# A transformer kernel's down projection: twelve 2x2 block products formed with seven products of sums

**Profile.** One profiled execution on the slowest core, in us unless ns is written; L12 is line 12 of the kernel. 1 busy time (PEld: TensorE's weight loads), 2 busy tenths in 40 slices (PEclk: granted clock), 3 DMA queues, 4 the chain that ended last, 5 costly groups with the idle time before them and its releaser, 6 DMA issues.

```text
span 1976.0 us, 26589 instructions
## 1 busy us (share of the span) xinstructions
PE 1961.1 (99%) x9658; PEld 1640.6 (83%) x9658; DVE 1166.9 (59%) x1392; ACT 945.2 (48%) x1256; POOL 80.1 (4%) x125
## 2 busy tenths in 40 slices
PE   9999999999999999999999999999999999999999
PEld 7888888887888888888778788888888888888887
DVE  6596655556667564554757986645454444444443
ACT  6365444444564554444655564544444444443343
POOL 4000000001200000000300100000000000000000
PEclk9999999999999999999999999999999999999999
DMA  8664555665765445665555435666666666656664
GB/s 286 197 221 131 161 168 163 194 194 158 252 178 193 141 155 147 196 198 182 167 171 162 147 129 181 194 190 191 191 190 182 190 191 190 188 180 215 204 203 129
DMA packets 204532, 360.67 MB, mean 183 GB/s; under 512 B 13201, under 2 KB 53184, under 8 KB 204176
## 3 DMA queue, kind: packets, MB, share of 16 engines
q1 hardware_dynamic: 199792, 346.15, 56.6%
q0 software_dynamic: 4640, 13.20, 2.3%
HBM read 357.20 MB, written 2.10 MB: 182 GB/s over the span
## 4 chain that ended last, share of the span: by engine, by line
PE 96%; DVE 2%; ACT 1%; issue 0%; DVEq 0%; ACTq 0%; POOL 0%; DMA 0%; POOLq 0%
PE psum L643 26%; PE psum L645 25%; PE psum L644 25%; PE psum L650 5%; PE psum L652 3%; PE psum L1348 1%; PE psum L759 1%; PE psum L1124 1%; PE psum L773 1%; PE psum L748 1%; PE psum L905 1%; DVE wl L608 1%; PE psum L1605 0%; PE psum L667 0%; PE psum L669 0%; PE psum L668 0%
## 5 line engine op out<-in xcount | busy, mean ns | idle before, releaser
L608 DVE TENSOR_TENSOR wl<-raw,wh 128x1024 fp32r<-128x1024 f32 (+1 forms) x655 | 774.1, 1196 | 640.4 <-ACT wh L600 632.7
L600 ACT ACTIVATE wh<-raw 128x1024 fp32r<-128x1024 f32 (+1 forms) x655 | 671.3, 1036 | 810.3 <-PE psum L645 673.4
L643 PE MATMUL psum<-wh,xs 128*128 128x512 f32 (+2 forms) x1584 | 615.5, 389 | 4.6 <-DVE xs L943 3.8
L645 PE MATMUL psum<-wh,xs 128*128 128x512 f32 (+2 forms) x1584 | 608.9, 384 | 0.0
L644 PE MATMUL psum<-wl,xs 128*128 128x512 f32 (+2 forms) x1584 | 608.6, 384 | 0.0
L643 PEld LDWEIGHTS psum<-wh,xs 128*128 128x128 f32 x1584 | 297.6, 188 | 66.4 <-DVE xs L943 6.5
L645 PEld LDWEIGHTS psum<-wh,xs 128*128 128x128 f32 x1584 | 297.5, 188 | 58.6
L644 PEld LDWEIGHTS psum<-wl,xs 128*128 128x128 f32 x1584 | 297.8, 188 | 56.7
L650 PE MATMUL psum<-xs,wh 128*128 128x512 f32 x512 | 181.6, 399 | 1.5 <-DVE wl L608 1.5
L652 PE MATMUL psum<-xs,wl 128*128 128x256 f32 x512 | 143.5, 280 | 0.0
L643 PE MATMUL psum<-wh,mh 128*128 128x512 f32 x360 | 141.6, 393 | 0.0
(11 more groups left out here) (428 smaller groups left out, 1495.7 us busy)
## 6 DMA issues: line engine op xcount, KB each, us to landing
raw<-in_w_in_dram SPq DMA_DIRECT2D x263, 512.0 KB, 4.5
raw<-in_w_out_dram SPq DMA_DIRECT2D x96, 512.0 KB, 3.8
raw<-in_w_gate_dram SPq DMA_DIRECT2D x88, 512.0 KB, 3.6
raw<-in_w_up_dram SPq DMA_DIRECT2D x88, 512.0 KB, 3.7
raw<-in_w_down_dram SPq DMA_DIRECT2D x80, 512.0 KB, 4.1
cmp_raw<-in_cmp_w_dram SPq DMA_DIRECT2D x16, 512.0 KB, 4.4
raw<-in_w_small_dram SPq DMA_DIRECT2D x16, 336.0 KB, 3.1
bias<-in_b_in_dram POOLq DMA_DIRECT2D x18, 256.0 KB, 4.0
```

Source lines behind the costliest of these rows:

```text
L600: act.activation(shaped(wh[:, n % SPLIT_SLOTS], unit)[:, 0:k, 0:unit.n], shaped(buffer, unit)[:, 0:k, 0:unit.n], ACT.Copy).then_inc(hi_don ...
L608: dve.tensor_tensor(out=shaped(wl[:, n % SPLIT_SLOTS], unit)[:, 0:k, 0:unit.n], in0=shaped(buffer, unit)[:, 0:k, 0:unit.n], in1=shaped(wh[ ...
L643: pe.matmul(o, ah_[:, kt, tok], hi_w, start=first, stop=False)
L645: ins = pe.matmul(o, al_[:, kt, tok], hi_w, start=False, stop=last)
```

**Old kernel.**

| | us |
|---|---|
| median of 3 runs | 1977.96 |
| lowest to highest | 1976.55 to 1978.06 |
| profiled execution, own time | 1977.77 |
| profiled execution, span | 1976.0 |
| TensorE products busy in the span | 1961.1 |
| VectorE busy | 1166.9 |
| ScalarE busy | 945.2 |

**Computes.**

```python
D_FF = 5632                       # 44 row tiles of 128
def second_block(x, ...):         # x: 256 tokens x 2048
    ...
    h2 = _rms_norm(x, norm2_g[l])
    x = x + (jax.nn.silu(h2 @ w_gate[l]) * (h2 @ w_up[l])) @ w_down[l]
    return x
```

**Change tried.** Two row tiles, two token blocks and two column groups make a 2x2 by 2x2 block product: eight block products (an "eight" is one unit of half of that) of three TensorE products each. For six pairs of row tiles in each of the two rounds, seven products of sums of blocks are formed (a "seven"). The sums of activations are formed once, in two batches of three pairs, by VectorE, and split by ScalarE and VectorE. The sums of weights are formed by VectorE in the raw buffers. A seven is four units (of 2, 2, 2 and 1 block products), which add into four more PSUM banks (4 to 7) and into banks 0 and 1; VectorE adds banks 4 to 7 to `x` in four pieces between the last units of a round. The two column groups of a round are now done side by side. The core of the diff:

```diff
+SEVEN_PAIRS = (4, 7, 10, 13, 16, 19)
+SEVEN_BATCH = 3
+DOWN_MIDDLE = "CCCSCCSCCSCCSCCSCS"
+EIGHT_FIRST = 2
 LAST_ROWS = 4
...
+class DownPlan:
...
+        eights = [pair for pair in range(20) if pair not in SEVEN_PAIRS]
+        first, middle = eights[:EIGHT_FIRST], iter(eights[EIGHT_FIRST:])
+        sevens = iter(range(len(SEVEN_PAIRS)))
+        for g in range(2):
+            for pair in first:
+                self.eight(g, (2 * pair, 2 * pair + 1), pair == first[0], False)
+        for kind in DOWN_MIDDLE:
+            if kind == "S":
+                self.seven(next(sevens))
+            else:
+                pair = next(middle)
+                for g in range(2):
+                    self.eight(g, (2 * pair, 2 * pair + 1), False, False)
+        self.last_seven_end = max(n for n, unit in enumerate(self.units) if unit.part is not None) + 1
+        self.halves_end = []
+        for g in range(2):
+            for j in range(LAST_ROWS):
+                self.eight(g, (40 + j,), False, j == LAST_ROWS - 1)
+            self.halves_end.append(len(self.units))
...
+    def eight(self, g, kts, first, last):
+        unit = Unit("w_down_2", ((0, GN),), kts, "t", g, "act", FFN_KT, first, last)
+        unit.raw = self.load(g, kts, len(self.units))
+        self.units.append(unit)
+    def seven(self, j):
+        pair, n = SEVEN_PAIRS[j], len(self.units)
+        kts = (2 * pair, 2 * pair + 1)
+        raws = [self.load(0, kts, n + 2), self.load(1, kts, n + 1)]
+        assert raws[0] % 2 == 0
+        for part, raw in enumerate((raws[0], raws[1], raws[0], None)):
+            unit = Unit("w_down_2", ((0, GN),), kts, "s", j, "act", FFN_KT, j == 0, j == len(SEVEN_PAIRS) - 1)
+            unit.part, unit.raw = part, raw
+            self.units.append(unit)
...
+SECOND_SUMS = 25
...
+        def seven_operands(unit):
+            a, b = unit.kts
+            hi, lo = slice(0, P), slice(P, T)
+            def of_sum(which):
+                return sum_high[:, unit.pair, which, :], sum_low[:, unit.pair, which, :]
+            return (((ah[:, a, hi], al[:, a, hi], 4), (ah[:, b, hi], al[:, b, hi], 0)),
+                    (of_sum(2) + (6,), of_sum(3) + (2,)),
+                    (of_sum(0) + (7,), (ah[:, b, lo], al[:, b, lo], 1)),
+                    (of_sum(1) + (5,),))[unit.part]
+        def multiply_seven(place, n, unit):
+            pe = nc.tensor
+            pe.wait_ge(lo_done, RAW_SLOTS + place.units + n + 1)
+            for k, (x_hi, x_lo, bank) in enumerate(seven_operands(unit)):
+                o, hi_w, lo_w = psum[:, bank, :], wh[:, n % SPLIT_SLOTS, k, :], wl[:, n % SPLIT_SLOTS, k, :]
+                first, last = unit.first and bank >= 4, unit.last and bank >= 4
+                pe.matmul(o, x_hi, hi_w, start=first, stop=False)
+                pe.matmul(o, x_hi, lo_w, start=False, stop=False)
+                ins = pe.matmul(o, x_lo, hi_w, start=False, stop=last)
+            ins.then_inc(unit_used, 1)
+        def seven_high(place, i, n, unit):
+            act = nc.scalar
+            if unit.part == 0:
+                return split_high(place, n, unit)
+            act.wait_ge(s("weight_sums"), 2 * seven_number(i, unit) + (2 if unit.part == 2 else 1))
+            if unit.part < 3:
+                return split_high(place, n, unit)
+            act.wait_ge(unit_used, place.units + n + 1)
+            act.activation(wh[:, n % SPLIT_SLOTS, 0, :], raw_more[:, 0, :], ACT.Copy).then_inc(hi_done, 1)
+        def seven_low(place, i, n, unit):
+            dve = nc.vector
+            if unit.part == 3:
+                dve.wait_ge(hi_done, place.units + n + 1)
+                dve.tensor_tensor(out=wl[:, n % SPLIT_SLOTS, 0, :], in0=raw_more[:, 0, :],
+                                  in1=wh[:, n % SPLIT_SLOTS, 0, :].bitcast(F32), op=ALU.subtract).then_inc(lo_done, 1)
+                return
+            split_low(place, n, unit)
+            if unit.part:
+                return
+            k = unit.raw
+            b11, b21, b12, b22 = (1 + 2 * (k % RAW_SLOTS) + j for j in range(4))
+            dve.wait_ge(raw_loaded[k % RAW_SLOTS + 1], 16 * (place.loads[k % RAW_SLOTS + 1] + k // RAW_SLOTS + 1))
+            dve.drain()
+            dve.tensor_tensor(out=raw_more[:, b11, :], in0=raw_more[:, b12, :], in1=raw_more[:, b11, :], op=ALU.subtract)
+            dve.drain()
+            dve.tensor_tensor(out=raw_more[:, 0:b12 + 1:b12, :],
+                              in0=raw_more[:, b22, :].unsqueeze(1).to_broadcast([P, 2, GN]),
+                              in1=raw_more[:, b11:b12 + 1:2, :], op=ALU.subtract)
+            dve.drain().then_inc(s("weight_sums"), 1)
+            dve.tensor_tensor(out=raw_more[:, b21, :], in0=raw_more[:, b21, :], in1=raw_more[:, 0, :],
+                              op=ALU.subtract)
+            dve.drain().then_inc(s("weight_sums"), 1)
...
+            for i in range(2):
                 place = down_place(i)
-                for g in range(2):
-                    for j, unit in enumerate(down_units(g)):
-                        load_unit(sp, place, g * DOWN_UNITS + j, unit, lambda unit, c0, w: rows(unit.weight, 0).rearrange(
-                            "(t p) n -> p t n", p=P)[:, unit.kts[0]:unit.kts[-1] + 1,
-                                                     bass.ds(i * (2 * GN) + g * GN, GN)])
+                for k, (g, kts) in enumerate(DOWN.raws):
+                    before = k - RAW_SLOTS if k < RAW_SLOTS else DOWN.released[k - RAW_SLOTS]
+                    sp.wait_ge(lo_done, RAW_SLOTS + place.units + before + 1)
+                    sp.dma_start(raw[:, k % RAW_SLOTS, 0:len(kts), :],
+                                 down_rows[:, kts[0]:kts[-1] + 1, (2 * i + g) * GN:(2 * i + g + 1) * GN])\
+                        .then_inc(raw_loaded[k % RAW_SLOTS], 16)
...
+                for n, unit in enumerate(DOWN.units[:DOWN_UNITS - LAST_ROWS * i]):
+                    if n == EIGHT_FIRST:
+                        pe.wait_ge(dve_mid_done, (ffn_place(FFN_STEPS) if i == 0 else pl).slots + 1)
+                    if unit.part is None:
+                        multiply(pl, n, unit)
+                    else:
+                        if unit.part == 0:
+                            if i == 0 and unit.pair == 0:
+                                pe.wait_ge(act_mid_done, down_place(0).slots + 1)
+                                pe.wait_ge(dve_mid_done, down_place(0).slots + 1)
+                            if i == 0 and unit.pair % SEVEN_BATCH == 0:
+                                pe.wait_ge(s("sums_low"), unit.pair // SEVEN_BATCH + 1)
+                            if i == 1 and unit.pair == 0:
+                                pe.wait_ge(s("sevens_added"), 1)
+                        multiply_seven(pl, n, unit)
+                    if i == 0 and n == SLOT_UNITS - 1:
+                        pe_stage(ffn_place(FFN_STEPS), 0, turn_act)
+                    if n + 1 == DOWN.halves_end[0]:
+                        pe_stage(pl, 0, nothing)
+                if i == 1:
+                    down_last(pl)
+                pe_stage(pl, 1, nothing)
...
+            def sums_high(batch):
+                part = slice(batch * SEVEN_BATCH, (batch + 1) * SEVEN_BATCH)
+                act.wait_ge(s("sums_formed"), batch + 1)
+                act.activation(sum_high[:, part, :, :], sums[:, part, :, :], ACT.Copy).then_inc(s("sums_high"), 1)
...
+            def form_sums(batch):
+                first, part = SEVEN_PAIRS[batch * SEVEN_BATCH], slice(batch * SEVEN_BATCH, (batch + 1) * SEVEN_BATCH)
+                step = SEVEN_PAIRS[1] - SEVEN_PAIRS[0]
+                chosen = slice(first, first + step * (SEVEN_BATCH - 1) + 1, step)
+                high, low = (a.rearrange("p (k two) t -> p k two t", two=2)[:, chosen, :, :].bitcast(F32)
+                             for a in (ah[:, :, :], al[:, :, :]))
+                tt(act_whole[:, :, :, :], high, low, ALU.add)
+                dve.drain()
+                a11, a21 = act_whole[:, :, 0, 0:P], act_whole[:, :, 0, P:T]
+                a12, a22 = act_whole[:, :, 1, 0:P], act_whole[:, :, 1, P:T]
+                tt(sums[:, part, 0, :], a21, a22, ALU.add)
+                tt(sums[:, part, 2, :], a11, a21, ALU.subtract)
+                dve.drain()
+                tt(sums[:, part, 1, :], sums[:, part, 0, :], a11, ALU.subtract)
+                dve.drain()
+                tt(sums[:, part, 3, :], a12, sums[:, part, 1, :], ALU.subtract)
+                dve.drain().then_inc(s("sums_formed"), 1)
+            def sums_rest(batch):
+                part = slice(batch * SEVEN_BATCH, (batch + 1) * SEVEN_BATCH)
+                dve.wait_ge(s("sums_high"), batch + 1)
+                tt(sum_low[:, part, :, :], sums[:, part, :, :], sum_high[:, part, :, :].bitcast(F32), ALU.subtract)\
+                    .then_inc(s("sums_low"), 1)
+            def add_sevens(i, piece):
+                left, right = (slice((2 * i + g) * GN, (2 * i + g + 1) * GN) for g in range(2))
```

(130 more changed lines are left out.)

**Effect.**

| | before | after |
|---|---|---|
| median (8 runs each, same chip), us | 1977.94 | 1982.99 |
| lowest to highest, us | 1976.55 to 1979.07 | 1981.07 to 1983.78 |
| profiled execution, own time / span, us | 1977.77 / 1976.0 | 1982.72 / 1980.7 |
| TensorE products | 9658 | 9622 |

What follows compares the result with a forecast made beforehand. The prediction took TensorE to bound the kernel and summed -8.2 us of products with +2.6, +2.8, +3.6 and +0.6 us of losses to +1.4 us: 1979.4 us, range 1975.5 to 1983.0.

Steps and rivals of the forecast that it cites:

- Saving of 36 products: Down projection: the change drops 36 TensorE products at 0.227 us of pitch each, worth 8.2 us.
- four plain units ahead of a seven: Before most sevens: four eights (10.9 us) cover VectorE's about 7 us for a seven, about 0.7 us to spare.
- The three exposed places: Second batch of activation sums and the ends of both rounds: not covered, losing 2.6, 2.8 and 3.6 us.
- The second batch of sums: Between the low part ending a seven and the next unit's: about 4.4 us of VectorE sums, 2.6 us lost.
- the end of the first round: VectorE adds four banks in pieces between low parts: about 2.8 us lost up to the next round's first unit.
- the last rows: End of the second round: rows go token block by token block, needing all four low parts sooner; 3.6 us lost.
- the close sevens and restarts: The seven that follows another after only two eights, and the restarts: about 0.6 us together.
- the sum's end: Whole kernel: saving and losses come to +1.4 us, so 1979.4 us, no difference beyond 0.2%.
- The way to slower that the prediction named: Exposed stretches: VectorE's drains between dependent sums cost 0.3 us more each, some ten add 3 us: 1982.4 us; slower 0.25.

**Why the prediction was wrong.**

The main cause, first: the seven products save TensorE 8.2 us, and waits for VectorE take 9.8 us back, because the new additions stand in VectorE's order ahead of low parts that TensorE is about to need; the waits then bring TensorE's granted clock to its lower level, for another 2.65 us in the profiled execution. With three things changed at once (the adding of the extra banks left out in both rounds, which leaves the output incomplete, the second batch of sums moved under plain units, and the addition at the start of the second round moved two units ahead), everything else of the change kept, the kernel took 1972.40 us against 1977.35 before, a ratio of 0.9975 (0.9966 to 0.9985).

- Saving of 36 products at 0.227 us each, 8.2 us, not 36 x 0.389: right. In the run just told the waits that are left cost 0.7 us, and TensorE's last product starts 8.0 us earlier than before (1963.94 against 1971.94 us), of which that execution was 0.7 us ahead already at 1725 us. That leaves 7.3 us, near the 8.2 - 0.7 = 7.5 us that were due.
- The claim that four plain units ahead of a seven cover VectorE's 7 us for it: right. No seven in the trace after waits in the first round, and one, that which follows another closely, waits 0.3 us in the second.
- The three exposed places and their sizes: right in kind, and close in size. The second batch of sums was put at 2.6 us and measured 2.4; the end of the first round 2.8, measured 3.1; the last rows 3.6, measured 4.0; the close sevens and restarts 0.6, measured 0.3 beside the restarts, which the other terms hold. In all 9.6 predicted, 9.8 measured. Moving the batch of sums alone took its gap away and gave 1979.51 us; leaving out the additions of the second round alone took the waits of the last rows away and gave 1979.01 us (both against 1977.55 before, with the changed kernel 5.05 us above its own before).
- The step that failed is the sum's end, "-8.2 + 2.6 + 2.8 + 3.6 + 0.6 = +1.4 us": it let TensorE go on at full speed behind each wait, and so put the lower clock at nothing without giving a reason. In the profiled execution the granted clock stood at 0.50 (1.2 GHz) from about 1969.5 to 1976.3 us and cost 2.65 us, which is most of the distance from +1.4 to the +4.7 us of the last product; 0.2 us more are the waits, and 0.4 us are spread. That turned "no difference beyond 0.2%" into slower by 0.26%. The measured 1982.99 us lies just inside the upper end of the stated range, 1983.0, by a cost that the sum did not hold.
- The way to slower that the prediction named, drains on VectorE that cost 0.3 us more each, did not happen: the second batch of sums, reckoned at 4.4 us, took 4.25 us from its first start to the next low part (1777.19 to 1781.44 us), four drains included. The time it gave, 1982.4 us, came out near the measured one by luck.

That waits can bring the clock down without any sevens was shown on the kernel before: with idle VectorE work that made TensorE wait at three places (8.5 us in the trace), the granted clock fell to half behind the third of three waits of 1.2 to 1.4 us in the last rows, which cost 1.6 us, and the kernel took 1987.66 us against 1977.35. With only two waits of 1.2 us there the clock stayed at 1.00 in the profile, and the kernel took 1980.38 us against 1977.55. The Trainium skill, "TensorE: Matmul & The Clock Gate", section "A second HAM failure mode: psum-queue depth-cycling", says of a bf16 kernel that its frequent short idles between groups of products made the clock swing between its two levels; these traces agree that short waits are enough, here of 1.2 to 1.4 us. Which wait tips it can't be foretold from these runs: the 2.3 us wait in the middle brought no fall in the profile of the changed kernel and one of 1.6 us in the profile of the kernel without the second round's additions.

Placing the same additions under larger units, with the order of sevens shifted for it, freed the last rows but not the seam of the rounds: there ScalarE then waited for loads, TensorE 2.0 us for VectorE's addition of the finished group, and the clock fell there for 1.7 us; the kernel took 1980.14 us against 1977.55. Whether an order with all its work can keep the whole saving was not tried.

**What to carry to other kernels.**

Price a change that trades TensorE products for work on another engine by the exact place of that work in the other engine's order: with a split ring of four, only TensorE's lead at that point can hide it. In this kernel the same batch of sums cost 2.4 us behind a seven and nothing behind a plain unit, and a single-row unit at the end of a round gives VectorE only six products, 1.36 us, to hide behind. Where TensorE will wait 1 to 2.3 us, once or several times close together, add a price for the lower clock behind the waits: it cost 1.6 to 2.65 us in the profiles here that show it, and one profile with two such waits does not show it. And before an exposed wait is moved, look at what stands next behind it: loads, a finished group's addition, and, as it seems, the third group's store came out as the new limits here.

**What the runs showed that was not expected.**

The third group's store on GpSimd's queue seems to set the end of the span once the last rows no longer wait: it is issued at 1962.02 us and the span ends at 1969.6 us without any bank additions, at 1969.44 and 1977.0 us without those of the second round, at 1970.39 and 1978.0 us with the additions under larger units, each 7.6 us later. In the changed kernel it is issued at 1972.24 us, and 7.6 us later is 1979.8 us, ahead of the end at 1980.7 us. That the store is the cause was not tried by itself. GpSimd's and SyncE's stores of the run without bank additions, from issue to landing:

```profile
out_dram<-x POOLq DMA_DIRECT2D x1, 512.0 KB, 3.6
out_dram<-x SPq DMA_DIRECT2D x2, 256.0 KB, 2.8
```

So 4 us of the 7.6 lie behind the landing of the data. In that run TensorE is done 8.0 us earlier than before, but the span is only 6.4 us shorter (1969.6 against 1976.0 us): the end behind the last product takes 1.6 us more.

The lower clock shows itself in a product's row: it starts 0.43 us behind the last in place of 0.227, and is 0.63 us long in place of 0.389.
